# A conditioned two-layer trunk on one core: a smaller conditioning head, gates made later, and column totals placed later in the down projection

### What is the reference?

```python
mod = (jax.nn.silu(c) @ w['ada_w'][l] + w['ada_b'][l]).reshape(B, 3, 3, D_MODEL)   # per sub-layer: shift, scale, gate

def modulate(x, g, shift, scale):
    return rms_norm(x, g) * (1.0 + scale[:, None, :]) + shift[:, None, :]

def add_branch(x, y, g, gate, weight):
    return x + weight * gate[:, None, :] * rms_norm(y, g)

def swiglu(h, w_gate, w_up, w_down):
    return (jax.nn.silu(h @ w_gate) * (h @ w_up)) @ w_down
```

### What was edited?

The head makes only the 16 tiles (2048 columns) of shift and scale of sub-layer 0. They come as eight groups of two tiles, on SP's queue in the order groups 0 to 2, x, groups 3 to 5, weight pair 0, groups 6 and 7, weight pair 1. PE makes tiles 4 to 7 and 12 to 15 by products with the weights as stationary operand and `c` as two moving columns (`head_product`); DVE makes tiles 0 to 3 and 8 to 11 (`head_steps`), which PE totals (`head_total`). The small constants go to ACT's queue. The first weight pair is split by ACT (`w_hi`) and DVE (`w_lo`), no longer by POOL. The gate of sub-layer 0 and the later ones come with FFN 0's and the following FFNs' chunks, and `condition_out` makes `gate_out` of FFN 0, 1 and 2 ahead of their last block. Chunks are counted in blocks of 512 columns: 3, 3 and 2 a block in FFN 0, 1 and 2, that is 1536, 1536 and 1024. The totals stand behind both units of the second and the third down pair.

```diff
-ADA_HALF = 6 * P
-ADA_PARTS = (2, 2, 1, 0)
+ADA_BLOCK = 4 * P
+ADA_PARTS = (3, 3, 2, 0)
...
+HEAD_GROUPS, GROUP_TILES = 8, 2
+HEAD_SUMS = (0, KD)
...
         def _(sp):
...
-            sp.wait_ge(ada_second_loaded[KD - 3], 16)
-            for s in range(2):
+            def first_weights(s):
                 sp.dma_start(raw[:, s], io["w_stream"][s]).then_inc(w_loaded[s], 16)
+            for g in (0, 1, 2):
+                head_load(g)
+            sp.dma_start(x[:], io["x_t"].rearrange("(k p) t -> p k t", p=P)).then_inc(x_loaded, 16)
+            for g in (3, 4, 5):
+                head_load(g)
+            first_weights(0)
+            for g in (6, 7):
+                head_load(g)
+            first_weights(1)
...
-            pool.wait_ge(w_loaded[0], 16)
-            for u in range(2):
-                split_unit(0, u, u)
...
+            def head_product(tiles):
+                for t in tiles:
+                    pe.wait_ge(head_loaded[t // GROUP_TILES], 16)
+                    for k in range(KD):
+                        pe.matmul(psum[:, 6, 2 * t:2 * t + 2], head_w[t // KD][:, t % KD, k, :], c_t[:, k, :],
+                                  start=(k == 0), stop=(k == KD - 1))
...
                         for j in range(KD // 2):
-                            unit(0, first + KD + j, hid_hi, hid_lo, None if j else ready)
-                            ada_total(ADA_CHUNKS_BEFORE[f] + kb, ADA_PARTS[f], j)
-                            unit(1, first + KD + j, hid_hi, hid_lo)
+                            for u in range(2):
+                                unit(u, first + KD + j, hid_hi, hid_lo, None if j or u else ready)
+                                if j in (1, 2):
+                                    ada_total(ADA_CHUNKS_BEFORE[f] + kb, ADA_PARTS[f], 2 * (j - 1) + u)
...
-            ada_product()
-            for part in range(4):
-                ada_total(0, 2, part)
-            ada_turn_rows()
+            head_product(range(4, 8))
+            norm_sum(0)
+            head_total(0)
+            head_product(range(12, 16))
+            head_total(1).then_inc(ada_turned, 1)
             ffn(0, FIRST["ffn0"], 0)
...
             act.wait_ge(in_loaded, 16 * N_IN)
+            act.wait_ge(x_loaded, 16)
             squares(0, x)
             rsqrt_mean(0)
-            act.wait_ge(ada_rows_made, 1)
-            act.activation(ada_rows.rearrange("p (b n) -> p b n", b=3), psum[0:2, 0:3, :], ACT.Copy)\
-                .then_inc(ada_rows_copied, 1)
+            act.wait_ge(w_loaded[0], 16)
+            for u in range(2):
+                act.activation(w_hi[:, u], raw[:, 0, u], ACT.Copy).then_inc(w_rounded, 1)
             modulate(0, 0)
...
-            for k in range(KD):
-                ada_step(0, k, 2, head=True)
+            for b in range(2):
+                head_steps(b)
+            for u in range(2):
+                dve.wait_ge(w_rounded, u + 1)
+                dve.tensor_tensor(w_lo[:, u], raw[:, 0, u], w_hi[:, u].bitcast(F32), ALU.subtract).then_inc(w_split, 1)
             dve.wait_ge(in_loaded, 16 * N_IN)
-            ada_add((ada_turned, 1), 0, 2)
-            ada_add((ada_rows_turned, 1), 2 * ADA_HALF // P, 2, 6)
+            ada_add(1, 0, ADA_HEAD_TILES, 6)
             dve.wait_ge(ada_added, ADA_HEAD)
-            conditions(0)
+            condition_in(0)
...
                 with dve.Fori(0, KB - 1) as kb:
                     block_of(kb, False)
+                if ADA_PARTS[f]:
+                    dve.wait_ge(ada_added, ADA_HEAD + KB * f + KB - 1)
+                    condition_out(s)
                 block_of(KB - 1, True)
```

More of the change, by code:

```diff
@@ L199, in build @@
         fox_fq = z[:, Z_W, :]
[L202 to L204 removed]
+        head_w = [Cutter(at[:])("t k n", t=ADA_HEAD_TILES // 2, k=KD, n=P) for at in (spare, spare_h)]
         cut = Cutter(arena)
@@ L265, in build @@
         ada_loaded = [sem(f"ada_loaded{k}") for k in range(KD)]
-        ada_second_loaded = [sem(f"ada_second_loaded{k}") for k in range(KD)]
+        head_loaded = [sem(f"head_loaded{g}") for g in range(HEAD_GROUPS)]
+        head_used = sem("head_used")
+        x_loaded = sem("x_loaded")
         c_loaded = sem("c_loaded")
@@ L536, in _, with head_total @@
         def _(pe):
-            def ada_product():
-                for k in range(KD):
[L541 to L554, removed]
+            def head_product(tiles):
[4 more added lines that the diff above has]
+                                  start=(k == 0), stop=(k == KD - 1))
+            def head_total(b):
+                pe.wait_ge(head_used, 2 * KD * (b + 1))
+                for i in range(ADA_BLOCK // P):
+                    t = HEAD_SUMS[b] + i
+                    for g in range(2):
+                        at = b * ADA_BLOCK + i * P
+                        mm = pe.matmul(psum[:, 6, 2 * t + g:2 * t + g + 1], ada_sum[:, g, at:at + P], ones[:, 0:1],
+                                       start=True, stop=True)
+                return mm
             def ada_total(c, parts, part):
                 pe.wait_ge(ada_used, 2 * KD * (c + 1))
-                products = [(t, g) for t in range(parts * ADA_HALF // P) for g in range(2)]
+                products = [(t, g) for t in range(parts * ADA_BLOCK // P) for g in range(2)]
                 n = len(products) // 4
@@ L1118, in modulate, with ada_load @@
                     op.then_inc(h32_ready, 1)
-            def ada_load(c, k, half, halves_in):
+            def ada_load(c, k, block, blocks):
                 act.wait_ge(ada_used, 2 * (KD * (c - 1) + k + 1))
-                act.dma_start(ada_w[:, k, 0:halves_in * ADA_HALF].rearrange("p (h n) -> p h n", h=halves_in),
-                              io["ada_w"][bass.ds(half, halves_in), k].rearrange("h p n -> p h n"))\
+                act.dma_start(ada_w[:, k, 0:blocks * ADA_BLOCK].rearrange("p (b n) -> p b n", b=blocks),
+                              io["ada_w"][bass.ds(block, blocks), k].rearrange("b p n -> p b n"))\
                     .then_inc(ada_loaded[k], 16)
@@ L1518, in _, with head_steps, ada_step @@
             then(dve.memset(y, 0.0))
-            def ada_step(c, k, parts, head=False):
-                n = parts * ADA_HALF
-                if k == 0 and not head:
+            def head_steps(b):
+                t, n = HEAD_SUMS[b], ADA_BLOCK // P
+                for g in range(t // GROUP_TILES, (t + n) // GROUP_TILES):
+                    dve.wait_ge(head_loaded[g], 16)
+                for k in range(KD):
+                    of = head_w[t // KD][:, t % KD:t % KD + n, k, :]
+                    for g in range(2):
+                        to = ada_sum[:, g, b * ADA_BLOCK:(b + 1) * ADA_BLOCK].rearrange("p (t n) -> p t n", n=P)
+                        if k == 0:
+                            op = dve.tensor_scalar(to, of, c_t[:, k, g:g + 1], None, ALU.mult)
+                        else:
+                            dve.wait_ge(head_used, 2 * KD * b + 2 * k + g - 1)
+                            op = dve.scalar_tensor_tensor(to, of, c_t[:, k, g:g + 1], to, ALU.mult, ALU.add)
+                        op.then_inc(head_used, 1)
+            def ada_step(c, k, parts):
+                n = parts * ADA_BLOCK
+                if k == 0:
                     dve.wait_ge(ada_turned, c)
                 for g in range(2):
-                    dve.wait_ge(ada_loaded[k], 16 * (c + 1))
+                    dve.wait_ge(ada_loaded[k], 16 * c)
                     if k == 0:
```

89 lines of the change are left out of this document (45 added, 44 removed).

### What does the profiler show before the change?

How to read it: one execution, slowest core, us unless ns; L and a number is a source line. 1 busy time by engine, 2 the same in 40 slices (tenths; PEclk the granted TensorE clock), 3 DMA queues, 4 the chain that set the end, 5 groups by cost and what they waited for, 6 DMA issues and landing times.

```text
span 3966.7 us, 63424 instructions
## 1 busy us (share of the span) xinstructions
PE 3697.3 (93%) x26506; PEld 3441.6 (87%) x26506; DVE 1991.0 (50%) x2200; ACT 580.2 (15%) x1157; POOL 2197.0 (55%) x956
## 2 busy tenths in 40 slices
PE   6999999899999899999899999989889997999997
PEld 3999999778567899999789999978878777999997
DVE  5734636549533737356553443566765335322334
ACT  2000000321332200000210000042132123000001
POOL 3767767556003567667666777756600005777775
PEclk9999999899789999999899999989999658999998
DMA  5333323243001324223122232212300001222221
GB/s 204 136 108 111 136 101 118 78 107 131 7 22 43 106 97 144 106 106 140 64 95 101 105 113 100 101 56 75 79 9 1 1 1 54 85 87 93 85 85 65
DMA packets 80752, 342.75 MB, mean 86 GB/s; under 512 B 13960, under 2 KB 17544, under 8 KB 50936
## 3 DMA queue, kind: packets, MB, share of 16 engines
q1 hardware_dynamic: 36976, 248.02, 17.6%
q10 hardware_dynamic: 43656, 93.04, 7.3%
HBM read 329.93 MB, written 11.11 MB: 86 GB/s over the span
## 4 chain that ended last, share of the span: by engine, by line
PE 74%; issue 12%; POOL 6%; DVE 5%; ACT 2%; ACTq 1%; POOLq 0%; DVEq 0%
PE psum L578 61%; POOL w_lo L494 3%; POOL w_hi L491 2%; PE psum L562 2%; DVE arena L1532 1%; PE psum L1001 1%; PE psum L983 1%; PE psum L943 1%; PE psum L955 1%; PE psum L1004 1%; PE psum L1002 1%; PE psum L958 1%; ACTq L1141 1%; PE psum L545 1%; PE psum L616 1%
## 5 line engine op out<-in xcount | busy, mean ns | idle before, releaser
L491 POOL TENSOR_TENSOR w_hi<-raw,one_col 128x1024 fp32r<-128x1024 f32 x464 | 934.7, 2014 | 1682.9 <-PE psum L600 829.4
L578 PE MATMUL psum<-h_hi,w_hi 128*128 128x272 f32 x5120 | 1489.5, 291 | 21.9 <-POOL w_lo L494 16.1
L578 PE MATMUL psum<-h_hi,w_lo 128*128 128x272 f32 x5120 | 1481.5, 289 | 0.0
L578 PE MATMUL psum<-h_lo,w_hi 128*128 128x272 f32 x5120 | 1477.8, 289 | 0.0
L494 POOL TENSOR_TENSOR w_lo<-raw,w_hi 128x1024 fp32r<-128x1024 f32 x464 | 1221.2, 2632 | 36.4
L578 PEld LDWEIGHTS psum<-h_hi,w_hi 128*128 128x128 f32 x5120 | 965.2, 189 | 43.1 <-issue 42.0
L578 PEld LDWEIGHTS psum<-h_lo,w_hi 128*128 128x128 f32 x5120 | 965.4, 189 | 0.2 <-issue 0.2
L578 PEld LDWEIGHTS psum<-h_hi,w_lo 128*128 128x128 f32 x5120 | 964.5, 188 | 0.0
L578 PE MATMUL psum<-hid_hi,w_hi 128*128 128x272 f32 x2048 | 607.4, 297 | 0.6
L578 PE MATMUL psum<-hid_hi,w_lo 128*128 128x272 f32 x2048 | 600.1, 293 | 0.0
L578 PE MATMUL psum<-hid_lo,w_hi 128*128 128x272 f32 x2048 | 598.0, 292 | 0.0
(11 more groups left out here) (284 smaller groups left out, 3328.3 us busy)
## 6 DMA issues: line engine op xcount, KB each, us to landing
raw<-in_w_stream SPq DMA_DIRECT2D x232, 1024.0 KB, 4.8
arena<-in_ada_w ACTq DMA_DIRECT2D x72, 768.0 KB, 5.6
arena<-in_ada_w ACTq DMA_DIRECT2D x32, 384.0 KB, 4.3
spare<-in_ada_w ACTq DMA_DIRECT2D x5, 768.0 KB, 16.9
rel_spread<-arena ACTq DMA_DIRECT2D x1, 3072.0 KB
spare_h<-in_ada_w ACTq DMA_DIRECT2D x3, 768.0 KB, 15.7
x<-in_x_t SPq DMA_DIRECT2D x1, 2176.0 KB, 18.6
out_y_t<-x SPq DMA_DIRECT2D x1, 2176.0 KB, 7.0
```

The source lines that it names most:

```text
L491: pool.tensor_tensor(w_hi[:, u], raw[:, s, u], one_col[:].broadcast_to([P, D]), ALU.mult)\
L578: mm = pe.matmul(psum[:, 2 * u + b, 0:HT], a[:, u, w], m[:, k, t], start=(k == 0 and i == 0), stop=(k == KD - 1 and i == 2))
```

### What were the times without the change?

| | |
|---|---|
| median of 3 runs | 3967.85 us (3966.62 to 3967.96) |
| span of the profiled execution | 3966.7 us |
| busy PE / PE weight load / DVE / ACT / POOL | 3697.3 / 3441.6 / 1991.0 / 580.2 / 2197.0 us |
| chain that ended last | PE 74%, issue 12%, POOL 6%, DVE 5% |
| head, up to FFN 0's first matmul | 74.4 us |
| a block of FFN 0 / FFN 2 / FFN 3 | 160.7 / 149.3 / 145.5 us |

### Faster or slower?

Faster: a run takes 1.8% less time than it did.

The changed kernel took 3898.43 us (median of 4 runs, 3883.69 to 3911.12) against 3967.23 (median of 4): ratio 0.9823, 95% interval 0.9803 to 0.9842. It is 1.8% faster, inside the range (3877 to 3908) and 8 us above the forecast of 3890. The profiled execution is the fastest of the four, 3883.69 us with a span of 3881.7.

A forecast was written before the change was run, and what follows sets the result against it. It took TensorE, 74% of the chain, as the bound, with gains only where PE stands still or runs slowly; 56.8 + 2.3 + 19.2 = 78.3 us took the profiled execution from 3966.7 to 3888.4, so 3890 was predicted, range 3877 to 3908.

The forecast's parts named there:

- The totals: FFN 0 and 1 down pairs: moving the totals removes waits, slow totals and slow units, less a new wait: 56.8 us.
- POOL's split: Second down pair, FFN 0 and 1: PE waits 0.4 us for POOL's weight split, eight times, 3.2 us given back.
- Rival 1: FFN 0 and 1: POOL's split stalls PE as long as the totals did, the clock falls again; 3946 us, chance 0.02.
- the slow first groups: FFN 0 and 1: first twelve totals after the wait take 2.29 us against 1.23; removing this eight times gains 8.5.
- FFN 2: FFN 2 blocks: wait of 4.2 and slower first groups of 1.1 go, wider totals cost 3.0; net 2.3 us gained.
- Rival 2: FFN 2 gate-up pairs: POOL is late and each pair loses what FFN 0's pairs lose; 3901 us, chance 0.07.
- a sign of being wrong that I had named: FFN 2: `w_lo` above 3 us there would show the prediction wrong.
- Rival 3: Head: product records cost like wide ones, 0.43 us each, first matmul at 93.8; 3928 us, chance 0.05.
- Rival 4: FFN 0 to 2: totals after every 6.1 us unit bring the clock down; 4051 us, slower, chance 0.04.
- The head: Start of the kernel: first matmul of FFN 0 comes at 55.2 in place of 74.39 us, a gain of 19.2.
- 0.18 and 0.149 for a record: Head: 0.18 us per record for the first product's records, 0.149 for the 96 records behind the norm sums.
- every record at half clock: Head's slow bound: all records at half clock and norm sums doubled, first matmul at 65.4 us, gain 9.

The follow-up runs named there:

- the places alone: The kernel before with only the new places of the column totals, its head, chunk widths and gates unchanged: 3910.41 us against 3968.63, ratio 0.9851.
- one unit's earlier totals: The changed kernel with its four groups of totals behind one whole unit in place of two: 3899.47 us, ratio 0.9804.
- The head alone: The changed kernel with the totals put back in their old places, behind the first unit of each down pair: 3966.13 us, ratio 0.9982.
- the change again: The changed kernel unaltered, run once more on another chip for more executions and another trace: 3905.59 us, ratio 0.9843.
- the change with the filling: The changed kernel with eight spare 272-column matmuls, read by nobody, on PE in the gap before attention: 3901.86 us.

### Why was the prediction right, and where it was not?

**The totals** (56.8 forecast) were right in mechanism and nearly in size: 160.72 to 153.88 is 6.84 a block, 54.7 in eight; the run with the places alone gives the same block, 153.87. The three things that were to vanish together, the wait, the slow totals and the slow units, did. The wait that takes their place, POOL's split, was put at 0.4 a block; the table of waits has 0.2 there, and one unit's earlier totals, which give POOL the time, save 0.45. Rival 1, that it would cost as much as the old wait, is refuted. Most of the missing 0.26 a block is a reading: the 16.8 of the earlier trace rows, 4.2 a block, is the idle time of the weight loads (PEld). PE's own rows, of FFN 0 and of FFN 2, have less:

```profile
L562 PE MATMUL psum<-ones,arena 128*128 128x1 f32 x192 | 27.0, 267 | 15.9 <-DVE arena L1532 15.9
...
L562 PE MATMUL psum<-ones,arena 128*128 128x1 f32 x96 | 12.0, 240 | 3.4 <-DVE arena L1532 3.4
```

That is 4.0 a block in FFN 0. The few hundredths left I have not taken apart: the new wait cost 0.45 and not 0.4, and the slow first groups, priced from one of 2.29, ran from 1.9 to 2.7.

**FFN 2** (2.3 forecast, 0.9 measured). The places alone gained 4.4 in that stretch, where the terms were 4.2 + 1.1; with PE's own 3.4 for the wait they are 4.5. The wider totals took 3.5 back, where the term was 3.0: a group of eight takes 0.79, not 0.56 + 0.19. Rival 2 did not come, though a sign of being wrong that I had named did: `w_lo` beside the wider steps took more than 3 us. The timeline of POOL and of VectorE in a gate-up pair of FFN 2, after:

```profile
2088.89 1.99 POOL L496 TENSOR_TENSOR w_hi<-raw,one_col 128x1024 fp32r<-128x1024 f32 x1 [1.54 <-PE psum L579]
2090.96 3.26 POOL L499 TENSOR_TENSOR w_lo<-raw,w_hi 128x1024 fp32r<-128x1024 f32 x1
2095.01 1.90 POOL L496 TENSOR_TENSOR w_hi<-raw,one_col 128x1024 fp32r<-128x1024 f32 x1 [0.79 <-PE psum L579]
```

```profile
2087.85 4.11 DVE L1552 SCALAR_TENSOR_TENSOR arena<-arena,c_t 128x1024 f32<-128x1024 f32 x2
```

`w_lo` is 3.26 where it overlaps the second step of 1024 columns, and 3.75 beside steps of 1536. The 2.41 of the earlier trace rows is its length without such an overlap, since the steps of 768 end at 2176.36, before it starts. So the two engines do lengthen each other. The Trainium skill, "SBUF — State Buffer", section "SBUF: two separate sides", has VectorE and GpSimd share a pair of ports that one instruction holds while the other engine's blocks, where VectorE's reads two inputs from SBUF and GpSimd's reads SBUF. These rows agree. But POOL still waits 0.79 for PE afterwards, so the block pays nothing. The slack was the right thing to read; a duration alone was a bad sign to name.

**Rival 3**, 0.43 for a record, did not come: none of the pieces above has more than 0.22. **Rival 4**, denser totals bring the clock down, is refuted in FFN 0 to 2: 1.00 in the down pairs of every block. The head alone showed the reverse, a block at 0.98 with the totals spread as before and a wait ahead of them.

**The head** (19.2 forecast, 10.8 in the profile of after, 14.1 to 14.4 in two others) held the term that was mis-sized: 0.18 and 0.149 for a record with a 128-column load. Of the 8.4 us, 1.2 are group 3 of the weights (landed at 21.0, forecast 19.8), 1.2 the first 32 records (6.99 for 5.8), 0.8 the norm sums (11.8 for 11.0), and 5.2 the 96 records behind them (39.84 to 59.32, 19.5 for 14.3). The slow ones take 6.99/32 = 0.218, 13.65/64 = 0.213 and 3.43/16 = 0.214. The full-clock 0.1025 doubled is 0.205, so 0.18 was too good to be a half-clock price, and the cause of it is a reading: "x11 in 2.0 us" at 66 to 68 us counts the records cut at the window's edges. The rows at 43 and 56 us above print x11 too, while the chain gives 0.213 a record, 9.4 in 2 us. The 0.149 was a mean over both clocks in a shorter run of records, taken where the longer run stays at the lower clock for most of its length. The bound "every record at half clock", 65.4, was the better guess: it used 0.18 and doubled norm sums, two errors that partly cancel.

The Trainium skill's figure for a load ("TensorE: Matmul & The Clock Gate", section "LDWEIGHTS (loading the stationary operand)") made it an estimated 0.107 a record. That agrees with the 0.105 of 16 totals at the higher clock (1.68/16, the change again) and is half of what the records take at 0.50. Clock, not columns, was what this term lacked.

**Attention** stood in no term and no range. It moved the profiled execution by 21.3 us, more than the whole head. The forecast's total of 78.3 lies between the two profiled executions, 85.0 and 68.7, and the first got there by a gain that was not the change's. Taken without attention, they are 63.7 and 68.7. The medians gained 68.8 (3967.23 less 3898.43), so the time fell into the range because the range left room for a slow end of the head.

### What carries over to other kernels?

A short wait of TensorE right ahead of long products costs more than itself: here 4 us of waiting also slowed the next products, and one whole unit of other work put in between removed both. Price a new product at both clock levels from a chain piece that holds at one level, its duration over its count, and never from the count in a short window, which includes pieces cut at its edges. Before believing a total, cut both traces at the same landmarks: a stretch that the change cannot reach may have moved by more than the term in dispute.

### What the hardware did that was not expected

The first 62 us of attention get a clock of 0.51 to 0.56 in all traces without spare products but one, and 0.92 in that one, with the same instructions; the program is then 21 us shorter. In that trace, the profile of after, the clock stood at 0.50 from 942 to 952 us and came back to 1.00 for good; PE worked without a pause from 948.0 to 975.5. In the trace of before it came back for about 3 us, PE stood still 3.0 us for VectorE's `neg_max`, and it fell again for 46. Two more traces, the places alone and the earlier totals, show the same with pauses of 2.9 and 1.8 us. But the change with the filling has no such pause, worked on, and stayed at 0.50, so the pause alone does not decide. Single runs some 22 us under their fellows (two of twelve with the head alone, two of five with the earlier totals, none of 45 of before) fit a shorter low level, though they have no trace. What decides it stays open.

The stretch behind FFN 2 (gated DeltaNet and FFN 3) was 1359.0 us in before and between that and 1364.0 in the traces of the others; no part of the change stands in it, and these 0 to 5 us are not explained either.
